# Forget bias and mask joined in tiles; gates behind the attention; expert weights by successive rows, the first ones loaded from within the mixer

## What was changed

The forget gate is projected first. Its running sums are spread over all partitions by 16 matmuls (jobs `fb0` to `fb7`) between the projections of k and v, copied to tiles, and joined with the mask there (`bias`), so that the attention adds them in the pass that scaled the bank before; the bias matmul in each score is gone. The jobs of the gates `gc` and `ga` come behind the attention. The six places of the expert weights lie elsewhere, and the first pair is loaded place by place as parts of the mixer end (`slot_free`). Every expert load reads 8 (or 4) successive rows for one partition, where it read rows 128 apart; to fit that, the norm ahead of the router and the product `e_act` write their results in permuted order. The router's weights and the gain have places of their own. The diff, cut to its core:

```diff
+                + ["f"] + [f"{m}{i}" for m in ("cc", "cu", "cb", "q", "k") for i in range(4)]
+                + [f"fb{i}" for i in range(H // 2)] + ["v00", "v01", "v10", "v11"]
+                + attention_jobs(0) + attention_jobs(1)
+                + [f"{m}{i}" for m in ("gc", "ga") for i in range(4)] + turned_jobs(0) + turned_jobs(1)
...
+        out.append(("w_in_2", 6 * D, FH, "f"))
...
-        x_ncum = diag[:, 0:2, :].rearrange("p a b -> p (a b)")
+        x_bias = [carve(rows, 6144, H, P), carve(rows, 12288, H, S)]
...
         def e_slot(s):
-            if s < NW:
-                base = ring[:, s, :]
-            else:
-                base = rows[:, (s - NW) * KD * BANK:(s - NW + 1) * KD * BANK]
+
+            n = len(PIECES)
+            base = (rows[:, 12288:16384], ring[:, (n - 3) % NW, :], ring[:, (n - 2) % NW, :],
+                    rows[:, 4096:8192], rows[:, 0:4096], ring[:, (n - 1) % NW, :])[s]
...
-            sp.wait_ge(emptied, JOB[("moe", 0, "r1")])
-            sp.dma_start(fin_gain, a["norm_final_g_2"].to_broadcast([P, D])).then_inc(fin_ready, 16)
+            sp.wait_ge(emptied, JOB[("mix", 0, "O1_7")])
+            sp.dma_start(e_gain, a["norm_ffn_g_2"].to_broadcast([P, D])).then_inc(e_given, 16)
+            sp.dma_start(e_router, a["w_router"].rearrange("(p k) n -> p k n", p=P)).then_inc(e_given, 16)
+
+            def slot_free(s):
+
+                if s == 3:
+                    sp.wait_ge(dve_step, STEP["dve"][("mix", 0, "m")])
+                elif s:
+                    sp.wait_ge(emptied, JOB[("mix", 0, {1: "ya3", 4: "o11", 2: "o01", 5: "o11"}[s])])
...
+                        else:
+                            slot_free(s)
...
-                        src = w[bass.ds(2 * i + e, 1), :, :].rearrange("e (k p) n -> p (e k) n", p=P)
+                        src = w[bass.ds(2 * i + e, 1), :, :].rearrange("e (p k) n -> p (e k) n", p=P)
...
+                    h0, h1 = heads_of(g)
+                    more = mask[:, 2 * P - w:].unsqueeze(1).to_broadcast([P, 2, w]) if bias is None else bias[:, h0:h1 + 1:2, :]
+                    link(V_.scalar_tensor_tensor(s, bank, -scale, more, ALU.mult, ALU.add))
...
+                got(key, f"fb{H // 2 - 1}")
+                later = causal.unsqueeze(1).to_broadcast([P, H, P])
+                V_.tensor_tensor(x_bias[0], x_bias[1][:, :, 0:P], later, ALU.add)
+                link(V_.tensor_tensor(x_bias[1][:, :, P:S], x_bias[1][:, :, P:S], later, ALU.add))
+                V("bias", key)
+                attend(key, 0, x_S, 1.0, x_bias[0])
+                attend(key, 1, x_S, 1.0, x_bias[1])
...
-                    norm(h[:, t, :], hn[:, t, :], gain)
+                    norm(h[:, t, :].rearrange("q (p k) -> q p k", k=KD), hn[:, t, :].rearrange("q (k p) -> q p k", k=KD),
+                         e_gain.rearrange("q (p k) -> q p k", k=KD))
...
-                    V_.tensor_tensor(e_act, e_silu, psum[:, 7, :], ALU.mult).then_inc(e_act_ready, 1)
+                    V_.tensor_tensor(e_act.rearrange("q (j p) -> q p j", p=P), e_silu.rearrange("q (p j) -> q p j", p=P),
+                                     psum[:, 7, :].rearrange("q (p j) -> q p j", p=P), ALU.mult).then_inc(e_act_ready, 1)
...
+                four("cu", x_gc)
+                four("cb", x_cb)
+                four("q", x_q, scale=FD ** -0.5)
+                four("k", x_k)
+                for i in range(H // 2):
+                    copy(key, f"fb{i}", x_bias[1][:, 2 * i:2 * i + 2, :])
+                for i in range(2):
+                    for t in range(NT):
+                        copy(key, f"v{i}{t}", x_v[:, t, i * BANK:(i + 1) * BANK])
                 for t in range(NT):
                     attend(key, t, x_S, x_pT, x_o[t])
+                four("gc", x_gc, func=ACT.Sigmoid)
+                four("ga", x_ga, func=ACT.Sigmoid)
...
+                    bank = open_bank(key, f"fb{i}")
+                    for e in range(2):
+
+                        pick = ident[0:FH, 2 * i + e:2 * i + e + 1].to_broadcast([FH, P])
+                        last = mm(bank[:, e * S:(e + 1) * S], pick, x_cum[0:FH, :], start=True, stop=True)
+                    close(key, f"fb{i}", last)
...
-                            mm(banks[e], x_q[half, hh // 2, t * P:(t + 1) * P], x_k[half, hh // 2, 0:w], start=True, stop=False)
-
-                            pick = ident[0:FH, hh:hh + 1].to_broadcast([FH, P])
-                            last = mm(banks[e], pick, x_ncum[0:FH, 0:w], start=False, stop=True)
+                            last = mm(banks[e], x_q[half, hh // 2, t * P:(t + 1) * P], x_k[half, hh // 2, 0:w], start=True, stop=True)
```

More of the change, by code:

```diff
@@ L70, in stage_jobs @@
         return (["x00", "x01", "x10", "x11"]
-                + [f"{m}{i}" for m in ("cc", "cu", "cb", "q", "k") for i in range(4)]
-                + ["v00", "v01", "v10", "v11", "f"] + [f"{m}{i}" for m in ("gc", "ga") for i in range(4)]
-                + attention_jobs(0) + attention_jobs(1) + turned_jobs(0) + turned_jobs(1)
+                + ["f"] + [f"{m}{i}" for m in ("cc", "cu", "cb", "q", "k") for i in range(4)]
+                + [f"fb{i}" for i in range(H // 2)] + ["v00", "v01", "v10", "v11"]
+                + attention_jobs(0) + attention_jobs(1)
+                + [f"{m}{i}" for m in ("gc", "ga") for i in range(4)] + turned_jobs(0) + turned_jobs(1)
                 + [f"yc{i}" for i in range(4)] + [f"ya{i}" for i in range(4)] + ["o00", "o01", "o10", "o11"])
@@ L91, in stage_steps @@
         if stage == "mix":
-            return (["xn0", "xn1", "abs", "cum"] + attention_order(0) + attention_order(1)
+            return (["xn0", "xn1", "abs", "cum", "bias"] + attention_order(0) + attention_order(1)
                     + ["n0", "n1", "convy", "m", "resid"])
@@ L196, in stage_pieces @@
         out = [("mix_gain", 0, D, "x11")]
+        out.append(("w_in_2", 6 * D, FH, "f"))
         for m, c in (("cc", 1), ("cu", 2), ("cb", 0), ("q", 3), ("k", 4)):
             out += two("w_in_2", [f"{m}1", f"{m}3"], c * D)
-        out += two("w_in_2", ["v01", "v11"], 5 * D) + [("w_in_2", 6 * D, FH, "f")]
+        out += two("w_in_2", ["v01", "v11"], 5 * D)
         for m, c in (("gc", 6), ("ga", 7)):
@@ L202, in stage_pieces @@
         return out + two("w_conv_out", ["yc1", "yc3"]) + two("w_att_out", ["ya1", "ya3"]) + two("w_out", ["o01", "o11"])
-    return [("moe_gain", 0, D, "x11"), ("w_router", 0, NG + NE, "r1")]
+    return []
 PIECES = [(key, piece) for key in STAGES for piece in stage_pieces(*key)]
@@ L330, in build @@
         e_PwT = carve(work, 5632, NT, P)
-        e_silu = carve(rows, 15360, F)
+        e_silu = carve(rows, 11264, F)
+        e_gain = px[:, 0, :]
+        e_router = px[:, 1, 0:KD * (NG + NE)].rearrange("p (k n) -> p k n", k=KD)
         e_act = carve(work, 6144, F)
@@ L345, in build @@
         e_cnt_i = sb("e_cnt_i", [P, 2], i32)
-        e_out = carve(rows, 12288, NT, D)
-        fin_gain = carve(rows, 14336, D)
+        e_out = carve(rows, 8192, NT, D)
+        fin_gain = carve(rows, 10240, D)
         const_ready = sem("const_ready")
@@ L366, in build @@
         experts_added = sem("experts_added")
+        e_given = sem("e_given")
         e_w = [sem(f"e_w{i}") for i in range(6)]
@@ L398, in piece_source @@
                 return a["norm_mix_g_2"].to_broadcast([P, D])
-            if what == "moe_gain":
-                return a["norm_ffn_g_2"].to_broadcast([P, D])
             w = {"w_down": a["mla_w_down"], "w_uq": a["mla_w_uq"], "w_ukv": a["mla_w_ukv"], "mla_w_o": a["mla_w_o"],
                  "gla_w_in": a["gla_w_in"], "gla_w_o": a["gla_w_o"], "w_in_2": a["w_in_2"],
-                 "w_conv_out": a["w_conv_out_2"], "w_att_out": a["w_att_out_2"], "w_out": a["w_out_2"],
-                 "w_router": a["w_router"]}.get(what)
+                 "w_conv_out": a["w_conv_out_2"], "w_att_out": a["w_att_out_2"], "w_out": a["w_out_2"]}.get(what)
             if w is None:
@@ L468, in _ @@
                 load_pair(0, i, i)
+                if i == 0:
+                    sp.wait_ge(dve_step, STEP["dve"][("mix", 0, "resid")])
+                    sp.dma_start(fin_gain, a["norm_final_g_2"].to_broadcast([P, D])).then_inc(fin_ready, 16)
             sp.wait_ge(dve_step, STEP["dve"][("moe", 0, "keys")])
@@ L598, in gain_piece, with attend @@
                 return piece_view(n)
-            def attend(key, t, Sb, scale):
+            def attend(key, t, Sb, scale, bias=None):
                 w = (t + 1) * P
@@ L611, in attend @@
                     bank = job_bank(key, f"S{t}_{g}")[:, 0:2 * w].rearrange("p (a w) -> p a w", a=2)
-                    link(V_.scalar_tensor_tensor(s, bank, -scale, mask[:, 2 * P - w:].unsqueeze(1).to_broadcast([P, 2, w]),
-                                                 ALU.mult, ALU.add))
+                    h0, h1 = heads_of(g)
+                    more = mask[:, 2 * P - w:].unsqueeze(1).to_broadcast([P, 2, w]) if bias is None else bias[:, h0:h1 + 1:2, :]
```

(50 more changed lines are left out.)

## The program it belongs to

```python
def forgetting_attention(q, k, v, f_logit, b_forget):
    log_f = log_sigmoid(f_logit + b_forget)          # 16 heads
    cum = cumsum(log_f, axis=1)
    s = (q @ k.T) / sqrt(64) + (cum[t] - cum[s])     # per head, causal
    return softmax(s) @ v

def token_mixer(h):                                  # h: 256 x 1024
    cb, cc, cu, q, k, v, f_logit, g_conv, g_att = split(h @ w_in)
    y_conv = (cb * (conv3(cc * cu) + conv_b)) @ w_conv_out
    y_att = forgetting_attention(q, k, v, f_logit, b_forget) @ w_att_out
    return (sigmoid(g_conv) * y_conv + sigmoid(g_att) * y_att) @ w_out

x = x + token_mixer(rmsnorm(x))
x = x + hier_moe(rmsnorm(x))    # 32 experts, 2 for each token:
                                # (silu(x @ w_gate) * (x @ w_up)) @ w_down, 1024 -> 512 -> 1024
out = rmsnorm(x)
```

## Where the time went without the edit

| what | value |
|---|---|
| median of the timed runs | 2857.39 us |
| profiled execution | 2845.61 us, span 2843.9 us |
| TensorE busy | 2282.2 us (80% of the span) |
| VectorE busy | 1178.7 us (41%) |
| ScalarE busy | 450.3 us (16%) |
| DMA | 867.97 MB, mean 305 GB/s |
| 2050 to 2100 us, granted clock | 0.70 |
| 2100 to 2150 us, granted clock | 0.50 |
| 2300 to 2350 us, granted clock and DMA | 0.95, 393 GB/s |
| 2450 to 2844 us, granted clock and DMA | 0.96, 353 GB/s |

### Its profile

The page is one execution under the profiler, slowest core; times in us unless marked ns, Lnnn a source line. Parts: engine busy times, 40 slices in busy tenths (PEclk is TensorE's granted clock), DMA queues, the critical chain, the costliest instruction groups (busy, mean ns, idle before and its releaser), DMA issues.

```text
span 2843.9 us, 22026 instructions
## 1 busy us (share of the span) xinstructions
PE 2282.2 (80%) x7840; PEld 1161.5 (41%) x7840; DVE 1178.7 (41%) x2827; ACT 450.3 (16%) x1149; POOL 1123.4 (40%) x1059
## 2 busy tenths in 40 slices
PE   4534799767998768989767777799999779999996
PEld 2322345224434224434222222388767443443442
DVE  3467655965356964355954444310011220000001
ACT  1201231111311111311111111100121011111110
POOL 0005666777566777657777777300000000000000
PEclk8666899999999999999999999899957879999998
DMA  5116999999999999999999999533501189999994
GB/s 199 52 56 236 380 338 389 383 343 398 398 365 368 389 344 403 399 346 387 385 358 393 408 409 409 232 141 132 177 30 60 39 329 395 393 393 393 395 394 168
DMA packets 299568, 867.97 MB, mean 305 GB/s; under 512 B 24368, under 2 KB 26928, under 8 KB 299456
## 3 DMA queue, kind: packets, MB, share of 16 engines
q0 software_dynamic: 147456, 536.94, 49.1%
q1 hardware_dynamic: 152000, 329.56, 31.3%
HBM read 865.37 MB, written 1.05 MB: 305 GB/s over the span
## 4 chain that ended last, share of the span: by engine, by line
PE 47%; DVE 15%; DMA 14%; POOL 14%; issue 6%; SPq 2%; ACT 1%; DVEq 0%; ACTq 0%
PE psum L1335 12%; PE psum L1434 11%; PE psum L1327 8%; POOL rows L519 7%; DMA rows<-in_peer_v,idx 7%; POOL rows L528 7%; DMA rows<-in_w_e_down 6%; PE psum L1604 4%; PE psum L1587 3%; DVE rows L767 3%; SPq L466 2%; PE psum L1316 2%; PE psum L1357 1%; PE psum L1531 1%; PE psum L1528 1%
## 5 line engine op out<-in xcount | busy, mean ns | idle before, releaser
L1434 PE MATMUL psum<-rows,diag 128*128 128x512 f32 x2048 | 1008.5, 627 | 267.7 <-DMA rows<-in_peer_v,idx 204.6
L519 POOL DMA_INDIRECT rows<-in_peer_u,idx x512 | 568.6, 1111 | 476.9 <-DVEq L550 231.2
L767 DVE CUSTOM_DVE_ANT_0 rows<-rows,px 128x1024 f32<-128x1024 f32 x512 | 618.0, 1225 | 326.9 <-DMA rows<-in_peer_u,idx 316.8
L1434 PEld LDWEIGHTS psum<-rows,diag 128*128 128x128 f32 x2048 | 369.6, 195 | 858.5 <-DMA rows<-in_peer_v,idx 459.6
L528 POOL DMA_INDIRECT rows<-in_peer_v,idx x512 | 551.2, 1077 | 208.4 <-issue 132.4
L1335 PE MATMUL psum<-work,ring 128*128 128x256 f32 (+1 forms) x1664 | 286.0, 335 | 1.4 <-ACT work L1034 1.4
L1335 PEld LDWEIGHTS psum<-work,ring 128*128 128x128 f32 x1664 | 261.3, 194 | 31.0 <-issue 5.2
L1143 ACT ACTIVATE diag<-ident,wgt 128x128 f32<-128x128 f32 x512 | 175.2, 391 | 454.5 <-DVE wgt L775 371.4
L1587 PE MATMUL psum<-ring,work 128*64 128x512 f32 x512 | 224.6, 594 | 4.2 <-DMA rows<-in_w_e_up 4.2
L1587 PE MATMUL psum<-rows,work 128*64 128x512 f32 x512 | 224.9, 594 | 0.0
L1327 PE MATMUL psum<-ring,work 128*128 128x512 f32 (+2 forms) x484 | 205.8, 582 | 7.2 <-ACT work L1034 5.1
(11 more groups left out here) (261 smaller groups left out, 1597.4 us busy)
## 6 DMA issues: line engine op xcount, KB each, us to landing
ring<-in_w_in SPq DMA_DIRECT2D x16, 2048.0 KB, 12.0
ring<-in_w_e_gate SPq DMA_DIRECT2D x16, 2048.0 KB, 14.7
rows<-in_w_e_gate SPq DMA_DIRECT2D x16, 2048.0 KB, 19.8
ring<-in_w_e_up SPq DMA_DIRECT2D x16, 2048.0 KB, 19.1
rows<-in_w_e_up SPq DMA_DIRECT2D x16, 2048.0 KB, 19.8
ring<-in_w_e_down SPq DMA_DIRECT2D x16, 2048.0 KB, 19.4
rows<-in_w_e_down SPq DMA_DIRECT2D x16, 2048.0 KB, 19.3
ring<-in_gla_w_in SPq DMA_DIRECT2D x12, 2048.0 KB, 22.3
```

Of the source, the lines that this page charges most:

```text
L519: pool.indirect_dma_start(out=u_rows[:, n % RU, :], out_offset=None, in_=a["peer_u"][g // 2], in_offset=bass.IndirectOffsetOnAxis(ap=idx[: ...
L767: V_.tensor_tensor_reduce(out=u, in0=u, in1=px[:, g % 2, :], scale=1.0, scalar=0.0, op0=ALU.mult, op1=ALU.add, accum_out=hid[:, r:r + 1]). ...
L1434: last = mm(psum[:, 6 + c, :], diag[:, n % DIAGS, :], v_rows[:, n % RV, c * BANK:(c + 1) * BANK], start=r == 0, stop=r == P - 1)
```

## A guess before measuring

The prediction took TensorE to bound the mixer's attention, and waits for weights to hold TensorE late in the experts. It summed 2857 - 20 (mixer) - 20 (experts) = 2817 us, range 2800 to 2840 us.

## Measured

Run time went down by 1.3%.

The changed kernel takes 2818.71 us, the median of 4 runs (2812.05 to 2821.74), against 2858.43 us for the kernel before (4 runs, 2843.57 to 2859.95). The ratio is 0.9865, with a 95% interval of 0.9835 to 0.9894: 38.6 us faster by it. The two profiled executions have spans of 2843.9 and 2817.9 us, 26.0 us apart: the profiled one of before took 2845.61 us, 12.8 us less than its median, and that of after 2819.59 us, 0.9 us more than its median. The unchanged first block ends 7.4 us later in the trace of after (1829.60 us instead of 1822.23). That is scatter and not the change: in a later run of the kernel before with other expert rows alone, the same first block ended at 1828.17 us. So stages are compared by their own lengths.

What follows compares the result with a forecast made beforehand.

Steps and rivals of the forecast that it cites:

- Attention: In the mixer's attention, the 31.1 us of bias matmuls beside the score matmuls go, and perhaps 5 us return as waits.
- The waits: In the attention, perhaps 5 us come back as waits on VectorE and ScalarE once the bias matmuls are gone.
- Broadcasts of the bias: In the mixer, 16 broadcasts of 256 columns add about 7 us: 32 passes at 0.217 us.
- The two additions that build the bias tiles: In the mixer, these two additions hide behind the projection of v.
- Gates behind the attention: In the mixer, gates beginning at half clock lose some 3 us; they cover the 4 us wait for the division.
- Experts: Loads in 16 KB runs bring a pair to 30.5 us; the 16 pairs end 20 us sooner against some 508 us.
- The step that TensorE would bind a pair: In the experts, a pair's transfers take at most 30.8 us, about TensorE's 30.38, so a pair takes 30.5 us.
- Strided writes: Strided writes on VectorE may cost 2 us.
- Early loads: In the experts, they bring little: the second pair's weights still wait for the first pair's gate matmuls.
- The way to slower: Expert loads read far-apart addresses; the rate falls to 350 GB/s, 36 us a pair, 2895 us. Slower by over 1%: 0.06.

## Review

### Why the prediction was right in its sum, and where its terms were off

The forecast was 2817 us in a range of 2800 to 2840, from 20 us saved in the mixer and 20 us in the experts; 2818.71 us was measured. The main cause has two parts of like size. The bias matmuls left the attention: it takes 63.67 us instead of 95.07, and the mixer up to the convolution's output projection is 20.4 us shorter with what was added elsewhere. No run took these matmuls out alone; that the saving is theirs rests on the traces, where 62.2 us of scores and bias became 22.0 us of scores, and on the run with the gates moved back, which lost only 0.7 us. And the expert weights are read in runs of 16 KB: the 16 pairs take 491.48 us instead of 508.47. With these runs alone in the kernel before, the pairs took 491.52 us and the kernel 2834.64 us, against 2853.84 for the kernel before beside it; with everything else of the change but the old runs, the pairs took 507.49 us and the kernel 2831.03.

- **Attention.** The forecast let 31.1 us of bias matmuls go and 5 us come back as waits. The waits were right: TensorE's idle time in the attention grew from 2.8 to 8.3 us. Its busy time fell by 36.9 us and not by 31.1 (from 92.25 to 55.35 us), since the score matmuls beside the bias became shorter too (31.1 us of them became 22.0). Why they did was not tried. Net 31.4 us were saved where 26 were forecast: a mis-sized term, low by 5 us.
- **Broadcasts of the bias.** Forecast 7 us, taken at full clock (0.217 us a pass). They took 10.30 us, and v behind them 2.0 us more. This term was mis-sized by 5 us the other way. The clock is the reason: TensorE was busy without a gap from 1990 to 2010 us, and the granted clock in four windows of 5 us was 1.00, 0.55, 0.50 and 0.93. At the pass time of the projections ahead of them (138.33 / 640 = 0.216 us) the broadcasts would be 6.9 us. The two additions that build the bias tiles (4.5 us of VectorE) hid behind v, as forecast.
- **Gates behind the attention.** Forecast: 3 us lost to half clock against 4 us of covered waits. Measured: 1.2 us lost to the clock, 2.7 us won (4.40 us of waits became the 1.75 us of the turn), and 0.8 us lost where the forecast had nothing: behind the gates' sigmoid ScalarE has to load the table of the exponential again, 1.28 us on the router's chain. With the gates ahead of the attention again and all else as changed, mixer and router took 468.87 us instead of 468.18, so their place is worth 0.7 us.
- **Experts.** The step that TensorE would bind a pair was right, and 20 us were forecast where 17.0 came. A pair takes 30.72 us and not 30.5, since the product `e_act` (silu of gate, times up) takes 1.03 us instead of 0.69, with 512-byte steps between the elements that it writes, and it stands on TensorE's chain. With w_e_down alone in the old rows, and so `e_act` in plain order, a pair took 30.38 us and the stage 486.04 us, still without waits for weights; that kernel took 2810.34 us (one run).
- **Strided writes.** Forecast: perhaps 2 us in all, for writes in permuted order on VectorE. They cost 5.4 us in the pairs and 2.8 us in the two norms ahead of the router (from 11.56 to 14.32 us for the stretch; each pass went from 1.23 or 1.30 us to 1.90 or 1.97). This is the term with the largest relative error, four times the forecast. The Trainium skill (SBUF — State Buffer, section "Door 1: The DMA port swizzle") says that each access that crosses to a new 16-byte line pays a penalty; these writes cross one with every element, and the trace agrees with about 0.65 ns more for each.
- **Early loads.** They were said to bring little. With the first pair loaded only behind the router's projection, the pairs took 491.52 us and the stretch ahead of them 469.03 instead of 468.18 us: under 1 us. The second pair's loads wait for the first pair's gate matmuls in either case.
- **The way to slower.** The forecast feared a fall of the rate to 350 GB/s, 36 us a pair and 2895 us in all. It did not occur: the rate rose to 418 to 439 GB/s. Its price was also reckoned 10 us too low: 16 pairs of 36 us are 576 us, 68 more than the 508 of before, and with 20 us saved in the mixer that is 2905 us.

The errors cancelled in the mixer only: attention 5 us better, broadcasts and v 5 us worse. The rest did not cancel. The traces, compared stage by stage behind the first block, show 33.4 us saved where the forecast had 40: the experts gave 3.0 us less, the stretch between the convolution's output projection and the first pair took 3.5 us more (norms and table load), the end 0.5 us more, and the mixer gave 0.4 us more. The medians are 39.7 us apart, but the ratio's interval allows 30 to 47 us, the kernel before scatters over 16 us, and its first block alone, unchanged, ended 6 us later in the run with the expert rows alone changed. So 33.4 and 40 us both fit the timed runs, and that 2817 lies within 2 us of 2818.71 is in part luck.

### What to carry to other kernels

When a stage is short of transfers by a few per cent, look at the length of the contiguous runs: a permuted contraction order cost nothing in the matmuls here (594 ns before and after) and lets each partition read successive rows. Pay attention to where the permutation is written back, since a strided write on the chain is paid in every round; leaving w_e_down in its 4 KB runs gave a stage 5.4 us shorter, still without waits. When work is moved behind other work, look also at the function tables on ScalarE: here the sigmoid behind the exponentials put a load of 1.28 us on a later chain. Loads made earlier gave at most 0.9 us here, as the next loads in the same cycle wait for the first computation anyway.

### What the runs showed of the hardware

TensorE's clock fell while it was busy without a gap. Windows of the changed kernel (start:end, length, then the busy us of PE, PEld, DVE, ACT and POOL, and the granted clock, the DMA share and GB/s): the broadcasts and the start of v, then from the attention, then the start of the gates.

```profile
1990.00:1995.00 5.00, 5.00 (x24) 4.08 (x23) 0.00 (x0) 2.16 (x4) 0.00 (x0) 1.00 0.38 113
1995.00:2000.00 5.00, 5.00 (x15) 3.97 (x14) 0.00 (x0) 2.02 (x4) 0.00 (x0) 0.55 0.79 277
2000.00:2005.00 5.00, 5.00 (x9) 2.52 (x9) 2.15 (x1) 1.19 (x2) 0.00 (x0) 0.50 0.22 85
2005.00:2010.00 5.00, 5.00 (x12) 2.09 (x12) 2.35 (x2) 0.00 (x0) 0.00 (x0) 0.93 0.00 0
...
2040.00:2045.00 5.00, 5.00 (x20) 4.09 (x20) 1.69 (x4) 2.44 (x12) 0.00 (x0) 0.50 0.19 71
...
2080.00:2085.00 5.00, 5.00 (x18) 3.74 (x18) 1.38 (x2) 2.01 (x7) 0.00 (x0) 0.50 0.00 0
...
2095.00:2100.00 5.00, 5.00 (x19) 4.20 (x19) 3.77 (x3) 1.56 (x2) 0.00 (x0) 0.71 0.00 0
2100.00:2105.00 5.00, 5.00 (x25) 4.41 (x24) 0.00 (x0) 0.60 (x1) 0.00 (x0) 1.00 0.00 0
```

The broadcasts, matmuls that use 16 partitions, run from 1991.81 to 2002.11 us. The clock goes from 2.4 to 1.2 GHz in the middle of them, and is back at 2.4 GHz between 2005 and 2010 us, when v, with all 128 partitions, has run for some microseconds. In the attention, where the scores use 64 partitions, the clock was 0.50 as well, also in windows in which PE was busy throughout. The Trainium skill (TensorE: Matmul & The Clock Gate, section "What's actually happening") has the gate follow how busy TensorE has been. Where the clock fell, the profile has TensorE busy for 5.00 of 5.00 us, so its busy column does not bear that out here. The measurement decides, and no run here separates the number of partitions from the other properties of these matmuls.

The gates behind the attention show the opposite: the clock was 0.71 in the five microseconds from 2095 on and 1.00 in the next, which cost 1.2 us. And what a wait for weights costs is more than the wait: with the old rows the w_e_down matmuls took 630 ns each in the mean instead of 595. The clock was part of it: behind one wait in that run the 32 matmuls took 8.78 us, at a granted clock of 0.55 in their first 3 us, and behind another 7.10 us, at 1.00. And a strided write of 4-byte elements cost VectorE about 0.65 ns for each element: 1.90 us instead of 1.23 for 128x1024.
